# Expert output rows stored by four two-dimensional transfers a pair in place of two three-dimensional ones

### Which function is being tuned?

```python
def _moe(h, grp_w, grp_b, exp_w, exp_b, w_gate, w_up, w_down):
    ...
    # tokens are sorted by expert, in blocks of MOE_BLOCK rows with one expert each
    def run(args):
        tok, wt, e = args
        xb = h_pad[tok]
        hid = jax.nn.silu(xb @ w_gate[e]) * (xb @ w_up[e])
        return (hid @ w_down[e]) * wt[:, None]

    ys = lax.map(run, (buf_tok.reshape(n_blk, MOE_BLOCK), buf_w.reshape(n_blk, MOE_BLOCK), blk_e))
    out = jnp.zeros((n_tok + 1, d), h.dtype).at[buf_tok].add(ys.reshape(cap, d))
    return out[:n_tok]
```

### What does the change do?

The rows of a pair leave in four transfers of 32 rows by 512 columns, one for each block u and each half of the columns c, in place of two transfers of 2 x 32 rows by 512 columns. Each transfer adds 16 to the semaphore, so that a pair adds 64 in place of 32. Which bytes go where stays as it was.

```diff
-                act.sem_inc(sems["y_stored"], 32)
+                act.sem_inc(sems["y_stored"], 64)
...
-                    act.wait_ge(sems["y_stored"], 32 * i + 32)
+                    act.wait_ge(sems["y_stored"], 64 * i + 64)
                     act.activation(yb, ps[:, 6, :], ACT.Copy).then_inc(sems["y_ready"], 1)
                     act.wait_ge(sems["y_ready"], i + 2)
                     for u in range(2):
-                        act.dma_start(y_rows[bass.ds(lane_block(u, pairs, i) * SLOTS, SLOTS), :].rearrange("s (c n) -> c s n", c=2),
-                                      yb[u * LANES:(u + 1) * LANES, :]).then_inc(sems["y_stored"], 16)
+                        for c in range(2):
+                            act.dma_start(y_rows[bass.ds(lane_block(u, pairs, i) * SLOTS, SLOTS), half_cols(c)], yb[lane(u, c), :]).then_inc(sems["y_stored"], 16)
...
-            pool.wait_ge(moe[0]["y_stored"], 32 * pairs)
+            pool.wait_ge(moe[0]["y_stored"], 64 * pairs)
```

### What did one profiled run look like?

How to read it: one execution, slowest core, us unless ns; L and a number is a source line. 1 busy time by engine, 2 the same in 40 slices (tenths; PEclk the granted TensorE clock), 3 DMA queues, 4 the chain that set the end, 5 groups by cost and what they waited for, 6 DMA issues and landing times.

```text
span 2391.0 us, 39215 instructions
## 1 busy us (share of the span) xinstructions
PE 1958.9 (82%) x15912; PEld 1419.4 (59%) x15912; DVE 1082.6 (45%) x2053; ACT 601.5 (25%) x1241; POOL 13.5 (1%) x21
## 2 busy tenths in 40 slices
PE   7999995675676655698876666779999999999998
PEld 4744653343343333476543343438898998998997
DVE  5676530111111111365421111117788778688876
ACT  4455521111111111235211111112443002334101
POOL 0000000000000000100000000000000000000000
PEclk9999998888888787799998888889999999999999
DMA  7298356767769777633799999995235456334453
GB/s 329 101 377 367 141 195 282 292 252 312 294 265 376 302 326 326 241 143 151 285 423 428 429 428 428 429 412 206 93 127 194 180 198 241 115 117 184 176 183 117
DMA packets 50199, 625.55 MB, mean 262 GB/s; under 512 B 5428, under 2 KB 6452, under 8 KB 11956
## 3 DMA queue, kind: packets, MB, share of 16 engines
q1 hardware_dynamic: 45008, 611.30, 62.8%
q0 software_dynamic: 1792, 6.29, 0.9%
q10 hardware_dynamic: 3300, 6.55, 0.8%
HBM read 614.43 MB, written 9.70 MB: 261 GB/s over the span
## 4 chain that ended last, share of the span: by engine, by line
PE 48%; DMA 37%; DVE 10%; ACT 2%; issue 2%; ACTq 1%; SPq 0%; POOL 0%; DVEq 0%; POOLq 0%
DMA y_rows<-E 21%; DMA ring<-in_ex_gate 12%; PE ps L1407 6%; PE ps L1408 6%; PE ps L1409 6%; PE ps L1879 4%; PE ps L2037 3%; PE ps L2038 3%; PE ps L2039 3%; PE ps L1886 3%; DMA ring<-in_w_layer 2%; PE ps L1754 1%; PE ps L1430 1%; DVE w_lo L2928 1%; ACTq L1175 1%
## 5 line engine op out<-in xcount | busy, mean ns | idle before, releaser
L1879 PE MATMUL ps<-ring,E 128*32 128x256 f32 x5312 | 350.6, 425 | 143.6 <-DMA ring<-in_ex_gate 93.4
L1879 PEld LDWEIGHTS ps<-ring,E 128*32 128x32 f32 x5312 | 201.3, 122 | 299.2 <-issue 225.5
L1409 PE MATMUL ps<-hn_hi,w_lo 128*128 128x256 f32 x928 | 262.3, 283 | 0.0
L2827 DVE TENSOR_TENSOR E<-E,ps 128x256 f32<-128x256 f32 x25 | 10.5, 421 | 504.9 <-ACT E L1167 357.9
L1886 PE MATMUL ps<-ring,E 128*32 128x512 f32 x1344 | 172.4, 656 | 31.3 <-DMA ring<-in_ex_down 30.2
L1409 PEld LDWEIGHTS ps<-hn_hi,w_lo 128*128 128x128 f32 x928 | 177.6, 191 | 0.0
L1892 PE MATMUL ps<-con,E 128*128 128x128 f32 x84 | 20.3, 328 | 178.2 <-DVE E L2827 166.6
L1407 PE MATMUL ps<-hn_hi,w_lo 128*128 128x256 f32 x480 | 138.2, 288 | 1.7 <-DVE w_lo L2928 1.7
L1408 PE MATMUL ps<-hn_lo,w_lo 128*128 128x256 f32 x480 | 135.6, 283 | 0.0
L2928 DVE TENSOR_TENSOR w_lo<-ring,w_hi 128x4096 fp32r<-128x4096 f32 x30 | 132.8, 4425 | 1.0
L1407 PE MATMUL ps<-hn_hi,w_hi 128*128 128x256 f32 x448 | 126.9, 283 | 0.0
(11 more groups left out here) (561 smaller groups left out, 3837.1 us busy)
## 6 DMA issues: line engine op xcount, KB each, us to landing
ring<-in_ex_up SPq DMA_DIRECT2D x64, 2048.0 KB, 18.7
ring<-in_ex_gate SPq DMA_DIRECT2D x62, 2048.0 KB, 17.2
ring<-in_ex_down SPq DMA_DIRECT2D x60, 2048.0 KB, 19.1
ring<-in_w_layer SPq DMA_DIRECT2D x56, 2048.0 KB, 8.6
ring<-in_w_static SPq DMA_DIRECT2D x33, 2048.0 KB, 15.1
ring<-in_ex_down SPq DMA_DIRECT2D x8, 1024.0 KB, 15.6
y_rows<-E ACTq DMA_DIRECT2D x50, 128.0 KB
E<-in_w_layer SPq DMA_DIRECT2D x2, 2048.0 KB, 13.1
```

What stands on the lines that cost most here:

```text
L1409: return pe.matmul(out, lo, xhi, start=False, stop=last)
L1879: ins = pe.matmul(ps[lane(u, h), 2 + w, 0:HALF], xg[:, k, lane(u, h)], weights[u][:, h * HALF:(h + 1) * HALF], start=k == 0, stop=k == KC - 1)
```

### What were the times without the change?

| | us |
|---|---|
| time, median of 3 runs | 2395.87 (2395.47 to 2396.17) |
| the profiled execution's time | 2392.66 |
| its span | 2391.0 |
| TensorE busy (matmul) | 1958.9 (82%) |
| VectorE busy | 1082.6 (45%) |
| ScalarE busy | 601.5 (25%) |
| the loop of the first mixture, 329 to 968 us | 639 |
| TensorE busy in the loop | 420.2 |
| DMA in the loop | 73% of the engines' time, 299 GB/s |
| GB/s in the best 40ths of the span | 428 to 429 |

### What happened to the run time?

New time over old: 0.9317, so faster.

The kernel takes 2231.56 us (median, 2231.25 to 2234.91), before 2396.02 us: the ratio is 0.9317, with a 95% interval from 0.9301 to 0.9333, and the difference 164.5 us. The span fell from 2391.0 to 2229.7 us, by 161.3 us. From the first to the last staging copy of the first mixture's loop before took 637.2 us (328.83 to 966.03), after takes 476.6 us (328.69 to 805.24): 160.6 us less, all but 0.7 us of the difference of the spans.

A forecast was written before the change was run, and what follows sets the result against it. The prediction took ScalarE's wait for the previous pair's store to bound the first mixture. Without it, 19.5 us a pair gave 488 us in place of 639 us, minus 150 us: 2245 us, range 2205 to 2290.

The forecast's parts named there:

- The sum of 41 us: First mixture's stores before: 64 rows on each of two engines, each row 0.55 us for a weight packet plus 0.09 us itself.
- the 5 us that the prediction gave it: Changed store in the first mixture: 16 engines, 8 rows an engine for the four transfers, 5 us, hidden under any pair.
- Two more issues a pair: ScalarE's queue: two added issues of 0.53 us, some 1.3 us with address work, beside TensorE's work unless ScalarE is last.
- the next limits: First mixture without the hold: 188.75 MB of weights at 428 GB/s need 441 us; 25 free pairs need about 400 us.
- 19.5 us a pair: First mixture's pace after the change, allowing for uneven loads and a two-expert ring: 488 us in place of 639 us.
- The way to the other side: Stores queue behind all weight transfers in flight; waits stay, two more issues on 13 held pairs add 17 us: 2413 us; slower 0.02.

### Why was the prediction right?

**The cause.** In the kernel before, ScalarE's copy into the one staging tile was held until the previous pair's store had landed. The loop became 160.6 us shorter because that hold is gone, and it is gone because the stores of a pair now use 16 DMA engines in place of two, as their packets show (16 surplus packets a transfer in place of 2, and 16 series in place of 2, below). For sizes 2, 4 and 16 that number was the size of the transfer's outermost dimension, and for 32 it was 16. With four transfers of outer size 2 a pair the kernel took 2411.8 us, with outer size 4 2288.1 us, with outer size 16 2232.6 us, all with the same bytes, the same number of transfers and every row in its place; before it took 2395 to 2396 us, after the change 2231.6 us. Four transfers in place of two bring nothing by themselves, and a third dimension costs nothing by itself.

**Where the 160.6 us lie.** TensorE waited 166.6 us in the loop for work that stood behind the hold; that wait went. Its waits for weights grew from 51.8 to 72.6 us, and its matmuls took 402.6 in place of 418.2 us, at a granted clock of 0.93 in place of 0.83. The prediction had no term for the clock; some 15 us of the saving came with it.

**How it was read.** The prediction counted packets: 66 a transfer before, 64 rows and 2 more, against 144 for a weight slab of 128 rows, and took the surplus for one per engine. The surplus goes with the outer size in every shape run: 34, 36 and 48 packets for 32 rows with outer size 2, 4 and 16, and 48 with the 32 rows outermost. The packets' own records show the surplus as packets of 4 bytes beside rows of 2048 (100, 400 and 1600 of them in the kernel before, with outer size 4 and after the change). They don't name the engine, so its number is read from their times. While weights come, the start of a packet is 0.687 us after that of the packet 2 places before it in 923 of 1300 cases in the kernel before (the 10 pairs whose store took over 35 us) and in 853 of 1206 with outer size 2 (9 pairs), after that of the packet 4 places before it in 1149 of 1820 with outer size 4 (13 pairs), and 16 places before it in 1365 of 3696 after the change (21 pairs), the most for any distance from 1 to 24 in each; the next is 6%, 7% and 13%. So the packets run in 2, 4 and 16 interleaved series, as many as there are surplus packets a transfer. One series is taken for one engine here; with that, the two stores of a pair in the kernel before put 64 rows and 2 surplus packets on each of two engines, and the four of the changed one 8 rows and 4 on each of 16.

**The wait.** The prediction had each row of the store take turns with one weight packet, 0.64 us a turn: 64 rows on each of two engines, 41 us. The runs bear out that the weights are what the store waits behind: with the loads left out of the loop the kernel before had no hold at all, 15.7 us in each of 24 steps from copy to copy. They bear out the turns too: the store's packets don't come in runs but one every 0.687 us on an engine, of which the row itself takes 0.084 us, and a 16 KB packet of the weights takes 0.611 us (medians); only 131 of 1300 packets in the held pairs of the kernel before follow the one ahead of them on their engine within 0.1 us. Over a whole held pair that is 38 us for 66 packets on two engines, 22 us for 36 on four and 7.6 us for 12 on sixteen (medians), some 0.6 us each. The sum of 41 us was a little short of the 45.2 us from the issue to the copy that it released, because it left out the 4 to 5 us from the first issue to the first packet. For the same reason, and because each engine has 12 packets with the surplus ones in place of 8, the changed store took longer than the 5 us that the prediction gave it: from the first issue to the last packet 11.2 us (median of the pairs with weights on the way). A free pair, one that isn't held, leaves 14.9 us from the first issue to the next copy, so this still costs nothing. That an engine serves a whole transfer at one turn is ruled out: with four transfers a pair on each engine in all three shapes, the time would then not have followed the number of packets.

**The issues.** Two more issues a pair were priced at 1.3 us. Two-dimensional ones take 321 ns in place of 529, so four take 1.86 us with the address work and two took 1.33 us: half a microsecond more, beside TensorE's work.

**What ends the pair now.** The prediction said that the next limits would be the weights (441 us at the best rate) and 25 pairs of TensorE's work (about 400 us), and took 19.5 us a pair. The loop now takes 476.6 us, with DMA busy 94% at 391 GB/s; 24 steps make 19.9 us a step. Ten steps are 15.7 us, seven 16.7 to 18.3 us and seven 25 to 31 us, and in the long ones TensorE waits for gate and up weights. With the weight loads left out of the loop the 24 steps took 376.8 us, so the weights now cost 100 us: 73 us of waiting and 26 us of slower matmuls at the lower granted clock (0.93 in place of 1.00).

The two limits were right, but the 19.5 us a pair was set above both without being worked out, and that it came so near 19.9 is partly luck. The term that was mis-sized is the multiplication: 25 pairs at 19.5 us, 488 us, were set against a stretch of 24 steps. So the saving was put at 150 us in place of the measured 160.6 in the loop and 164.5 in the time; with 24 steps the same rate would have given a loop of 468 us and a saving of 169 us, a little too much.

**The way to the other side.** The rival was that the store queues behind all weight transfers in flight, whatever its shape. It fell: then the waits would have stayed with 16 engines too, and no copy waited for a store there.

### What carries over to other kernels?

Count the packets of a transfer: here the surplus over its rows was the number of DMA engines that it used, 2 for the slow store and 16 for a weight slab. Then look at its outermost dimension. The runs had 2, 4, 16 and 32 there, on the side of `y_rows`: surplus packets of 2, 4, 16 and 16, and, while weights came, 43, 26, 12 and 11 us for the 128 KB of a pair. So for a small transfer that shares the engines with a stream like this one (391 GB/s in the loop) an outermost dimension of 16 or 32 was worth two more transfers a pair; other sizes were not run. Where a staging tile has only one buffer, the landing of its store stands against the time between two uses; here 45 us against 16 made a hold, and 11 us made none.

### What was not expected of the hardware?

- The same 128 KB of a pair take, from the first issue to the last packet, 43 us on 2 engines, 26 us on 4 and 11 us on 16 while weights come (medians of the pairs where the store met them; all queues together moved 396 GB/s from 536 to 575 us of the kernel before, 430 from 722 to 744 us with outer size 4 and 428 from 442 to 449 us after the change), and 7.5 us on 2 engines when no weights come.
- On an engine shared with the weight stream a 2 KB row of the store takes 0.084 us itself but gets a turn only every 0.687 us, and the 4-byte packets get turns as the rows do: 30 of 40 have a store packet 0.687 us before them, and 994 of 1280 rows (the 10 pairs whose store took over 35 us in the kernel before).
- The issue on ScalarE's queue depends on the shape (medians): 321 ns for 32 x 512, 529 ns for 2 x 32 x 512, 566 ns for 16 x 2 x 512, 618 and 633 ns for 2 x 16 x 512 and 4 x 8 x 512.
- The granted TensorE clock in the loop rose as its waits went, with the same matmuls: 0.83 before, 0.93 after, 1.00 without weight loads. That is the share of full speed, averaged over stretches at 0.50 and at 1.00; TensorE's busy time in the loop went from 418 to 403 to 376 us. In one long step after the change the clock was at 0.50 where the matmuls began behind waits of 3.33 and 5.26 us.
